# Attention values product turned round: values and ones stationary, exponentials of four heads moving

**Trace summary.** The page is one execution under the profiler, slowest core; times in us unless marked ns, Lnnn a source line. Parts: engine busy times, 40 slices in busy tenths (PEclk is TensorE's granted clock), DMA queues, the critical chain, the costliest instruction groups (busy, mean ns, idle before and its releaser), DMA issues. The chain is left out here.

```text
span 2846.1 us, 41945 instructions
## 1 busy us (share of the span) xinstructions
PE 2522.5 (89%) x17419; PEld 2278.4 (80%) x17419; DVE 1156.3 (41%) x1729; ACT 655.7 (23%) x983; POOL 164.4 (6%) x187
## 2 busy tenths in 40 slices
PE   6899999978999799956999677796999999999991
PEld 2688899971999688855999677686999999999991
DVE  4100000013454456645554234553444444454446
ACT  3211111110332133323444322322111111111101
POOL 1000000000110000011210000011000000000003
PEclk8899999999999899987999888898999999999996
DMA  4322222126552423110000532322111111101004
GB/s 185 123 106 78 79 84 79 71 91 227 178 190 83 158 93 103 52 55 17 19 15 11 195 131 66 118 82 90 44 44 44 44 44 44 44 25 42 29 0 155
DMA packets 93960, 237.62 MB, mean 83 GB/s; under 512 B 16262, under 2 KB 53590, under 8 KB 85018
## 3 DMA queue, kind: packets, MB, share of 16 engines
q1 hardware_dynamic: 61660, 170.05, 17.2%
q10 hardware_dynamic: 28224, 50.81, 4.7%
q0 software_dynamic: 3968, 15.21, 1.6%
HBM read 179.20 MB, written 56.90 MB: 83 GB/s over the span
## 5 line engine op out<-in xcount | busy, mean ns | idle before, releaser
L2222 DVE TENSOR_TENSOR merged<-merged,ps 128x512 f32<-128x512 f32 x396 | 272.4, 688 | 379.2 <-PE ps L55 375.5
L55 PE MATMUL ps<-h_hi,ffn_whi 128*128 128x384 f32 x1056 | 354.0, 335 | 16.4 <-DVE ffn_wlo L2214 16.4
L55 PE MATMUL ps<-h_lo,ffn_whi 128*128 128x384 f32 x1056 | 358.5, 340 | 0.0
L55 PE MATMUL ps<-h_hi,ffn_wlo 128*128 128x384 f32 x1056 | 357.9, 339 | 0.0
L323 DVE TENSOR_TENSOR prj_wlo<-prj_raw,prj_whi 128x2048 fp32r<-128x2048 f32 (+1 forms) x21 | 48.0, 2298 | 456.3 <-ACT prj_whi L347 456.3
L55 PEld LDWEIGHTS ps<-h_hi,ffn_whi 128*128 128x128 f32 x1056 | 199.0, 188 | 34.6 <-DVE ffn_wlo L2214 16.8
L55 PEld LDWEIGHTS ps<-h_lo,ffn_whi 128*128 128x128 f32 x1056 | 198.3, 188 | 17.7
L55 PEld LDWEIGHTS ps<-h_hi,ffn_wlo 128*128 128x128 f32 x1056 | 199.0, 188 | 0.0
L55 PE MATMUL ps<-prj_whi,h_hi 128*128 128x512 f32 (+1 forms) x432 | 162.6, 376 | 22.9 <-DVE prj_wlo L323 20.4
L55 PE MATMUL ps<-h_hi,prj_whi 128*128 128x384 f32 x480 | 161.4, 336 | 5.8 <-PE ps L55 5.0
L55 PE MATMUL ps<-prj_whi,h_lo 128*128 128x512 f32 (+1 forms) x432 | 161.9, 375 | 0.0
(11 more groups left out here) (322 smaller groups left out, 4822.6 us busy)
## 6 DMA issues: line engine op xcount, KB each, us to landing
ffn_raw<-in_w_ffn_in SPq DMA_DIRECT2D x22, 1024.0 KB, 5.6
gat_ada<-in_w_ada SPq DMA_DIRECT2D x8, 2048.0 KB, 8.0
mrg_bg<-bg_dram POOLq DMA_DIRECT2D x24, 576.0 KB, 4.1
tok_dram<-prj_tst ACTq DMA_DIRECT2D x45, 256.0 KB, 2.0
feat_dram<-prj_fst ACTq DMA_DIRECT2D x20, 576.0 KB, 2.8
ffn_oraw<-in_w_ffn_out SPq DMA_DIRECT2D x22, 512.0 KB
prj_raw<-in_w_tok SPq DMA_DIRECT2D x10, 1024.0 KB, 6.7
prj_raw<-in_w_feat SPq DMA_DIRECT2D x10, 1024.0 KB, 4.9
```

Source lines behind the costliest of these rows:

```text
L55: mm = pe.matmul(out, lhs[a], rhs[b], start=first and n == 0, stop=last and n == 2)
L2222: v.tensor_tensor(dst, dst, ps[:, OUT + u % 2, :], ALU.add).then_inc(added, 1)
```

**Starting point.**

- median of 3 runs: 2846.22 us (2845.71 to 2847.77)
- profiled execution: 2847.92 us, span 2846.1 us
- TensorE busy in the span: 2522.5 us (89%)
- VectorE, ScalarE busy in the span: 1156.3 us (41%), 655.7 us (23%)
- stretch 1361 to 1560 us (latent attention): TensorE busy throughout, granted clock 1.00
- reciprocals after a group, L1809: 1345.8 (first) to 1579.8 us (last), x16
- values product, L1600: x1152 records, 270 ns, two records a product
- zeroing product L1598, transposes L1608: x16, 280 ns; x36, 276 ns
- VectorE, mean of one: multiply L1810 (128x256): 424 ns
- negate L1805 (128x1); addition L2222 (128x512): 154 ns; 688 ns
- ScalarE, exponential L1697 (128x512): 597 ns

**Reference program.**

```python
def one(qblk):                      # a block of 128 queries
    s = jnp.einsum('bqkgd,bskd->bkgqs', qblk, k).astype(jnp.float32) * scale
    p = jax.nn.softmax(s, axis=-1).astype(v.dtype)
    return jnp.einsum('bkgqs,bskd->bqkgd', p, v)
...
if cache is None:
    y_at = _block_attention(aq, ak, av)                       # 128 context tokens, 128 keys
else:
    keys = jnp.concatenate([_apply_rope(ak, cos, sin), cache['k'].astype(ak.dtype)], axis=1)
    vals = jnp.concatenate([av, cache['v'].astype(av.dtype)], axis=1)
    y_at = _block_attention(_apply_rope(aq, cos, sin), keys, vals)   # 1024 tokens, 1152 keys
```

**Change tried.** The values tile gets 128 columns for each key/value head: its 64 values and 64 ones, the values first for head group 0 and last for group 1. It becomes the stationary operand, and the 512 exponentials of four heads move, so one product a key tile gives an output with features on one half of the partitions and the sums of exponentials, repeated 64 times, on the other. The reciprocal is taken of that half (64 partitions, 512 columns) and written to the half of the features, and the multiply (64 x 512) writes straight into the tile that is stored. The zeroing product, the output transposes with their copy, and the tile they read are gone, and the semaphore counts are renumbered. The context tokens' product is changed in the same way.

```diff
--- before.py
+++ after.py
@@ -1425,8 +1425,7 @@
         kr = ph.sb("kr", [P, NK, KV, HD])
         kpart = [ph.sb("kparthi", [P, NK, KV, 2 * HD], F32R), ph.sb("kpartlo", [P, NK, KV, H1], F32R)]
         kt = [ph.sb(f"kt{n}", [P, KV, NK * P], F32R) for n in ("hi", "lo")]
-        va = ph.sb("va", [P, NK, KV, H1])
-        nil = ph.sb("nil", [1, G * H1], BF16)
+        va = ph.sb("va", [P, NK, KV, 2, HD])
         unit, zero = ph.sb("unit", [P, NK, KV]), ph.sb("zero", [P, G, 1])
         kss, kms, krs, khalf = (ph.sb(n, [P, NT * KV]) for n in ("kss", "kms", "krs", "khalf"))
         grow = ph.sb("grow", [P, 2, HD])
@@ -1444,9 +1443,8 @@
         prc, ptc = ph.sb("prc", [P, AH * P]), ph.sb("ptc", [P, AH * P])
         pt = [ph.sb(f"pt{i}", [P, G * P]) for i in range(3)]
         mx = ph.sb("mx", [P, 2])
-        rs = ph.sb("rs", [P, KV, G])
-        mxc, rsc = ph.sb("mxc", [P, AH]), ph.sb("rsc", [P, AH])
-        y = ph.sb("y", [P, AH, HD])
+        rs = ph.sb("rs", [P, G * P])
+        mxc = ph.sb("mxc", [P, AH])
         yt = ph.sb("yt", [P, 4, P])
         names = ("load qload const knd kpow kout ktm kte qd qpow rope cpart qtm qte csmm cmx cex cptm cpte comm cdone "
                  "part s1 mx nm ptm pte s2 ex pv on yout kv dve")
@@ -1456,7 +1454,8 @@
         SHIFTS = range(0, 3)
 
 
-        use = lambda i, k: 2 + 5 * i + k
+        use = lambda i, k: 2 + 4 * i + k
+        half = lambda kv: slice(kv * HD, kv * HD + HD)
 
         @block.sync
         def _(sp):
@@ -1469,9 +1468,9 @@
                 sp.dma_start(q[:].rearrange("p h d -> p (h d)"), g.tok_dram[0:P, C_AQ:C_AQ + AH * HD]).then_inc(sem["qload"], 16)
                 for kv in range(KV):
                     src = g.tok_dram[:, C_AV + kv * HD:C_AV + kv * HD + HD]
-                    sp.dma_start(va[:, 0:8, kv, 0:HD], src[CTX:T, :].rearrange("(t p) v -> p t v", p=P)).then_inc(sem["kv"], 16)
-                    sp.dma_start(va[:, 9, kv, 0:HD], src[0:CTX, :]).then_inc(sem["kv"], 16)
-                    sp.dma_start(va[:, 8, kv, 0:HD], io["cache_v"][:, kv * HD:kv * HD + HD]).then_inc(sem["kv"], 16)
+                    sp.dma_start(va[:, 0:8, kv, kv, :], src[CTX:T, :].rearrange("(t p) v -> p t v", p=P)).then_inc(sem["kv"], 16)
+                    sp.dma_start(va[:, 9, kv, kv, :], src[0:CTX, :]).then_inc(sem["kv"], 16)
+                    sp.dma_start(va[:, 8, kv, kv, :], io["cache_v"][:, kv * HD:kv * HD + HD]).then_inc(sem["kv"], 16)
             sp.wait_ge(sem["qd"], 4)
             sp.dma_start(q[:].rearrange("p h d -> p (h d)"), g.tok_dram[P:2 * P, C_AQ:C_AQ + AH * HD]).then_inc(sem["qload"], 16)
             sp.wait_ge(sem["kpow"], 3)
@@ -1486,8 +1485,8 @@
         @block.gpsimd
         def _(gp):
             gp.memset(khalf[:], -0.5).then_inc(sem["const"], 1)
-            gp.memset(va[:, :, :, HD:H1], 1.0).then_inc(sem["const"], 1)
-            gp.memset(nil[:], 0.0).then_inc(sem["const"], 1)
+            for kv in range(KV):
+                gp.memset(va[:, :, kv, 1 - kv, :], 1.0).then_inc(sem["const"], 1)
             gp.wait_ge(sem["const"], 1)
             gp.wait_ge(sem["knd"], 3)
             gp.tensor_tensor(krs[:], kms[:], khalf[:], ALU.pow).then_inc(sem["kpow"], 1)
@@ -1560,8 +1559,8 @@
             pe.wait_ge(sem["cpte"], 1)
             pe.wait_ge(sem["kv"], 96)
             pe.wait_ge(sem["const"], 3)
-            for c in range(AH):
-                mm = pe.matmul(ps[:, c // G, c % G * H1:c % G * H1 + H1], ptc[:, c * P:c * P + P], va[:, 9, c // G, :],
+            for kv in range(KV):
+                mm = pe.matmul(ps[:, kv, :], va[:, 9, kv, :, :].rearrange("p a d -> p (a d)"), ptc[:, kv * G * P:(kv + 1) * G * P],
                                start=True, stop=True)
             mm.then_inc(sem["comm"], 1)
 
@@ -1594,26 +1593,14 @@
                 pe.wait_ge(sem["ex"], 9 * n + j + 4)
                 if j == 0:
                     pe.wait_ge(sem["on"], n + 1)
-
-                    pe.matmul(ps[:, OB, 0:G * H1], nil[:, 0:P], nil[:], start=True, stop=False)
-                for a in range(G):
-                    mm = pe.matmul(ps[:, OB, a * H1:a * H1 + H1], pt[j % 3][:, a * P:a * P + P], va[:, j, kv, :],
-                                   start=False, stop=j == NT - 1 and a == G - 1)
-                mm.then_inc(sem["pv"], 1)
-
-            def output(u, i):
-                pe.wait_ge(sem["on"], 2 * i + 1)
+                pe.matmul(ps[:, OB, :], va[:, j, kv, :, :].rearrange("p a d -> p (a d)"), pt[j % 3][:],
+                          start=j == 0, stop=j == NT - 1).then_inc(sem["pv"], 1)
+
+            def group(i, kv, more):
+
+                n, nkv = 2 * i + kv, 1 - kv
+                u = use(i, 2 * kv)
                 pe.wait_ge(sem["pte"], u)
-                for t in range(4):
-                    mm = pe.transpose(ps[:, PT, t * P:t * P + P],
-                                      y[:, 2 * t:2 * t + 2, :].rearrange("p h d -> p (h d)"), g.ident[:])
-                mm.then_inc(sem["ptm"], 1)
-
-            def group(i, kv, more):
-
-                n, nkv = 2 * i + kv, 1 - kv
-                u = use(i, 0 if kv == 0 else 3)
-                pe.wait_ge(sem["pte"], use(i, 0 if kv == 0 else 3))
                 if more:
                     if kv == 0:
                         pe.wait_ge(sem["part"], 2 * i + 2)
@@ -1629,10 +1616,8 @@
                         shift_scores(n + 1, nkv, a)
                     if j >= 2:
                         values(n, kv, j - 2)
-                    if j == 3 and kv == 0:
-                        output(use(i, 1), i)
                 if more:
-                    shifts(n + 1, nkv, use(i, 2 if kv == 0 else 4))
+                    shifts(n + 1, nkv, u + 1)
                 values(n, kv, NT - 2)
                 values(n, kv, NT - 1)
 
@@ -1649,7 +1634,6 @@
                 group(i, 1, True)
             group(7, 0, True)
             group(7, 1, False)
-            output(use(7, 3), 8)
 
         @block.scalar
         def _(act):
@@ -1669,7 +1653,6 @@
             act.wait_ge(sem["cptm"], 1)
             act.activation(ptc[:].rearrange("p (a n) -> p a n", a=2), ps[:, 6:8, :], ACT.Copy).then_inc(sem["cpte"], 1)
             act.sem_inc(sem["ex"], 3)
-            act.sem_inc(sem["yout"], 16)
 
             def queries(u, kv):
                 act.wait_ge(sem["ptm"], u + 1)
@@ -1679,26 +1662,23 @@
                 act.wait_ge(sem["ptm"], u + 1)
                 act.activation(qm[kv][0:H1, :], ps[0:H1, PT, :], ACT.Copy).then_inc(sem["pte"], 1)
 
-            def output(u, i):
-
-                act.wait_ge(sem["ptm"], u + 1)
-                act.wait_ge(sem["yout"], 16 * i + 16)
-                act.activation(yt[:].rearrange("p t n -> p (t n)"), ps[:, PT, :], ACT.Copy).then_inc(sem["pte"], 1)
-                act.wait_ge(sem["pte"], u + 1)
+            def output(i):
+
+                act.wait_ge(sem["on"], 2 * i + 1)
                 act.dma_start(g.y_dram[2 * 4 * P:, bass.ds(i * P, P)].rearrange("(t p) n -> p t n", p=P), yt[:]).then_inc(sem["yout"], 16)
 
             def group(i, kv, more):
                 n = 2 * i + kv
                 if more:
-                    queries(use(i, 0 if kv == 0 else 3), 1 - kv)
+                    queries(use(i, 2 * kv), 1 - kv)
                 for j in range(NT):
                     act.wait_ge(sem["s2"], 9 * n + j + 1)
                     act.wait_ge(sem["pv"], 9 * n + j + 1)
                     act.activation(pt[j % 3][:], ps[:, ST + j % 3, :], ACT.Exp, scale=QS).then_inc(sem["ex"], 1)
                     if j == 3 and kv == 0:
-                        output(use(i, 1), i)
+                        output(i)
                 if more:
-                    shifts(use(i, 2 if kv == 0 else 4), 1 - kv)
+                    shifts(use(i, 2 * kv + 1), 1 - kv)
 
             queries(0, 0)
             shifts(1, 0)
@@ -1707,8 +1687,8 @@
                 group(i, 1, True)
             group(7, 0, True)
             group(7, 1, False)
-            output(use(7, 3), 8)
-            act.wait_ge(sem["yout"], 16 * 10)
+            output(8)
+            act.wait_ge(sem["yout"], 16 * 9)
 
         @block.vector
         def _(v):
@@ -1788,12 +1768,10 @@
             norm_a(2)
             norm_b(2, qtab[:, 1])
             v.wait_ge(sem["comm"], 1)
-            r4 = rsc[:].rearrange("p (k a) -> p k a", k=KV)
-            yk = y[:].rearrange("p (a k) d -> p k a d", k=KV)
-            heads = lambda bank: ps[:, bank, 0:G * H1].rearrange("p (a n) -> p a n", a=G)
+            flat_y = yt[:].rearrange("p t n -> p (t n)")
             for kv in range(KV):
-                link(v.reciprocal(r4[:, kv], heads(kv)[:, :, HD]))
-                ins = v.tensor_tensor(yk[:, kv], heads(kv)[:, :, 0:HD], r4[:, kv].unsqueeze(2).broadcast_to([P, G, HD]), ALU.mult)
+                link(v.reciprocal(rs[half(kv), :], ps[half(1 - kv), kv, :]))
+                ins = v.tensor_tensor(flat_y[half(kv), :], ps[half(kv), kv, :], rs[half(kv), :], ALU.mult)
```

(33 more changed lines are left out.)

**Effect.** Slower: a run takes 1.8% more time than it did.

The changed kernel takes 2897.37 us (median of 4 runs, 2896.19 to 2898.44) against 2846.71 us before (4 runs). The ratio is 1.0178, with a 95% interval of 1.016 to 1.0195: 50.7 us slower. Slower was forecast, by 36 us, and the time lies within the range. The profiled execution has a span of 2895.9 us.

A forecast was written before the change was run, and what follows sets the result against it. It took TensorE, never resting in attention, as the bound, with small VectorE work hidden. Boundaries 27 us, context tokens 7 us, and at the end 3.5 us more less about 1.5 us gave +36 us: 2882 us, range 2861 to 2906.

The forecast's parts named there:

- The value product costs about the same turned round, and some 0.7 us of TensorE a group goes: Latent attention: a key tile's value product takes about 0.87 us against 0.9; dropping zeroing, transposes and copy saves about 0.7 us.
- The reciprocal of 512 columns takes 3.4 us: VectorE's division after each group: at 6 to 7 ns a value, 512 columns instead of 4 take 3.4 us.
- The way to a faster kernel: Reciprocal streams at about 1 ns a value, taking 0.7 us; saved TensorE work gives about 2837 us; chance of faster 0.09.
- VectorE works in order, so the split and the next group's first maximum come late, and TensorE's second shift product with them: 2.2 us a boundary, 1.8 us net: Group boundaries: second shift product 2.2 us later, less 0.4 us of saved TensorE work; 27 us over 15 boundaries.
- The context tokens add 7 us and the end 2: Context: two reciprocal-multiply pairs in series add 7 us while TensorE waits; end: 3.5 us come, about 1.5 us go.
- The sum, +36 us: Whole kernel: boundaries, context tokens and end together add 36 us, giving 2882 us; chance of slower 0.89.

**Why the prediction was right, and which term it lacked.**

The main cause of the 50.7 us (2846.7 to 2897.4 us) is the reciprocal of the sums of exponentials. The ones beside the values repeat each sum on 64 partitions, and its queries lie along the columns, so VectorE takes 512 columns where it took 4: 3.36 us instead of 0.18. With that reciprocal replaced by a copy of the same size in the latent groups, so that the division is left out there and everything else of the change is in place, the kernel took 2842.6 us, 0.2% less than before the change. TensorE pays for it twice: it waits for VectorE behind each group, and its clock falls behind the wait in most groups.

- *The value product costs about the same turned round, and some 0.7 us of TensorE a group goes.* Right. Two key tiles take 1.88 us after and took 1.90 us before. With the copy in place a period (from one group's end to the next one's, fifteen in all) took 14.93 or 15.29 us, and before the change 15.62 or 16.01: 0.7 us less, 10.4 us over fifteen periods.
- *The reciprocal of 512 columns takes 3.4 us.* Right: 3.36 us. It was read from two small ones, 182 ns for four values and 192 ns for six, against 154 ns for a one-value operation, which gave 6 to 7 ns a value; the large one gives (3355 - 182) / 508 = 6.2 ns. The two small ones alone, 10 ns apart for two values, would have given 5 ns and 2.7 us: that the fixed part of another operation, a negation, fits the reciprocal was a guess that came out. The way to a faster kernel, a reciprocal at the multiply's 1 ns a value and 2837 us, is close to what the copy measured, 2842.6 us; the division does not run at that pace. The Trainium skill, in "VectorE: DVE Perf Modes", section "First, the fixed hardware budget", says that reciprocal runs as an iterative divide with a repeat count of 8. With the 0.96 GHz of that page's "Specifications" an estimate of eight cycles a value would be 4.3 us. The direction agrees with the trace, the size does not: 6.2 ns are six such cycles, and the measurement decides.
- *VectorE works in order, so the split and the next group's first maximum come late, and TensorE's second shift product with them: 2.2 us a boundary, 1.8 us net.* Right in the delay: in the boundary read, that product starts 6.3 us after the reciprocal and started 4.0 us after it before, 2.3 us later, but the wait that it named is the smaller one. The multiply that frees the output bank comes late too, and TensorE stops there first: 28.7 us in all over fifteen boundaries, against 5.4 us for the maximum. With the split moved behind the first maximum the second wait was gone and the periods at full clock fell from 17.7 to 17.1 us. With TensorE kept at work in the wait, so that its clock stayed full, the fifteen periods took 262.9 us, 28.9 more than the 234.0 of before, where 27 were forecast. That it comes so near is in part luck, for both of its terms were too small: the waits cost 39.3 us where 2.2 us a boundary are 33, and the saved work of TensorE gave back 10.4 us where 0.4 us a boundary are 6.
- *The context tokens add 7 us and the end 2.* The first is right: the two pairs of reciprocal and multiply run in series, 8.2 us where they took 1.3, while TensorE waits, and the first latent group ends 7.4 us later. At the end, from the last reciprocal to the issue of the last store, 4.1 us replace 2.0, as forecast; the span keeps 0.5 us of it.
- *The sum, +36 us, was 15 us short.* The step that failed is a missing term: it priced the waits as time lost and not what they do to TensorE's clock. Around the waits the granted clock fell from 1.00 to 0.50, from 2.4 to 1.2 GHz, for some 3 us in 10 of 15 periods (mean 0.91 of the period). That the measured time still lies between 2861 and 2906 us is owed to the width of that range: no term of the sum held this cost. Unused products put into the wait, with no other edit, took the kernel from 2897.4 to 2882.6 us and the fifteen periods from 275.9 to 262.9 us: 13 us of clock. The Trainium skill, in "TensorE: Matmul & The Clock Gate", section "HAM oscillation — how this bites in real kernels", describes a kernel whose waits for data make the clock fall so that the next products start at half rate. The trace agrees: the pair of records of one key tile took 1.91 us behind a wait and 1.02 us a little later. The waits of that kernel are longer, some 3 to 5 us; here the clock fell at the end of a wait of 1.9 us, or in one of 0.5 us some 1.5 us behind one of 1.8, and the measurement decides. Waits of 1.9 and 0.3 us stand at boundaries where it did not fall; what decides between them stays open.

So the 41.9 us of the fifteen periods are 39.3 us that the reciprocal's waits cost at full clock (262.9 less the 223.6 with the copy), less 10.4 us saved (234.0 - 223.6), plus 13.0 us of clock; 7.4 us ahead of them and 0.5 us behind make up the rest.

**What to carry to other kernels.**

When an operand is turned round, follow what is done with the output: a layout that costs TensorE nothing can move a division from 4 columns to 512, and VectorE pays by columns, however many partitions hold the same number: the multiply of 64 partitions by 512 columns took 689 ns, an addition of 128 by 512 took 688. Price a reciprocal apart from other element-wise work: it took 3.36 us for 512 columns where a copy took 0.69. Small ones in the trace give the order of its cost per column (5 to 7 ns here), and a large one would give it surely. A short wait put into a TensorE that never rested costs the wait and what the clock loses behind it. In the changed kernel the second part was 13 of some 52 us; with the same reciprocal added to the kernel before it was at least 76 of 120 us.

**What the runs showed of the hardware that was not expected.**

The same added reciprocal in the kernel before the change, ahead of its own small one, cost not 47 but 120 us (2966.5 us). Every second group ran at a granted clock of 0.52 to 0.57 from one boundary to the next, 27.5 to 28.3 us long with TensorE busy nearly throughout, while the groups between took 17.9 to 18.3 us at full clock or close to it. With seven unused products of 512 columns in each wait that kernel took 2890.4 us, the groups 17.7 to 18.3 us but for the last one. So some 76 us hung on whether TensorE worked during waits of less than 2 us. In the changed kernel, whose value product moves 512 columns and loads weights a quarter as often, the low clock ended some 3 us after it began; why it held so much longer with the products of 65 columns was not tried.
